# A weight ring of 20 slots in place of 18, biases in four row groups, five turns per loop body

### What does this kernel compute?

```python
def moe(h, w_router, b_router, w1, b1, w2, b2):
    N, D = h.shape                       # 288, 1024
    logits = jnp.dot(h, w_router) + b_router
    top_v, top_i = lax.top_k(logits, TOP_K)
    gates = jax.nn.softmax(top_v, axis=-1)
    ...
    def expert_block(args):
        xb, e = args
        a = jnp.dot(xb, w1[e]) + b1[e]                 # w1: 1024 x 2048
        x_glu = jnp.minimum(a[:, :D_FF], SWIGLU_LIMIT)
        x_lin = jnp.clip(a[:, D_FF:], -SWIGLU_LIMIT, SWIGLU_LIMIT)
        mid = x_glu * jax.nn.sigmoid(SWIGLU_ALPHA * x_glu) * (x_lin + 1.0)
        return jnp.dot(mid, w2[e]) + b2[e]             # w2: 1024 x 1024
    ...                                  # gated sum of the rows of each token
```

### Which lines change?

The ring has 20 slots. A new one lies in `kv_rows`, filled once the key and value rows are stored; the other, `late_slot`, is two pieces of 4 KB a partition that lie 1762 words apart, over the attention bias table (which also holds the norm's gain) and over the routing tables, filled when routing is done. The small tables `prm`, `wr` and `top` move in behind it. The first biases are four row groups of 32 experts by 512 columns in `uni`, in place of 128 rows by 2048 columns of which 32 rows are not zero, so each of the four bias matmuls now contracts over its own 32 rows. The second biases and the last norm's gain move to `kv_rows`. The loop body has five experts written out. Several semaphores of the early stages become one (`xn`).

```diff
 NPIECE = 12
-NSLOT = 18
-TURNS = NSLOT * 2 // NPIECE
+NSLOT = 20
+TURNS = 5
...
 C_ALL = 2146
+APART = C_ALL - C_BP
...
-        con = sb("con", [P, C_ALL])
+        low = sb("low", [P, C_BP + 2 * APART])
+        con = low[:, 0:C_ALL]
+        late_slot = low[:, C_BP:].rearrange("p (m n) -> p m n", m=2)[:, :, 0:D]
+        g_row, routing = late_slot[:, 0, :], late_slot[:, 1, :]
+        low_at = [C_BP + APART + D]
+
+        def low_buf(n):
+            low_at[0] += n
+            return low[:, low_at[0] - n:low_at[0]]
+
...
-        b2_rows = uni[0:3 * NEXP, 8128:8128 + D]
-        g_row = con[:, C_BP:C_BP + D]
+        b1_rows = uni[:, 6464:6464 + 512]
 
...
-        b1_rows = kv_rows[:, :, :, :].rearrange("p a t n -> p (a t n)")[:, 0:2 * DFF]
+        kvr_flat = kv_rows[:, :, :, :].rearrange("p a t n -> p (a t n)")
+        b2_rows = kvr_flat[0:3 * NEXP, 2048:2048 + D]
+        g_last = kvr_flat[:, 2048:2048 + D]
...
         slots = [ring_w[:, n, :] for n in range(8)]
-        slots += [tmp[:, 0:2048], tmp[:, 2048:4096], w_glu.rearrange("p j n -> p (j n)"), mixer[:, 0:2048]]
+        slots += [kvr_flat[:, 0:2048], tmp[:, 0:2048], tmp[:, 2048:4096], w_glu.rearrange("p j n -> p (j n)"), mixer[:, 0:2048]]
         slots += [ring_w[:, n, :] for n in range(8, NPIECE)]
-        slots += [accT.rearrange("p c t -> p (c t)")[:, 0:2048], uni[:, 7392:9440]]
+        slots += [uni[:, 7392:9440], accT.rearrange("p c t -> p (c t)")[:, 0:2048]]
+        slots = [flat.rearrange("p (m n) -> p m n", m=2) for flat in slots] + [late_slot]
...
         par = sb("par", [P, 256])
         ld = sb("ld", [P, 4])
-        prm = sb("prm", [P, 24, NI])
+        prm = low_buf(24 * NI).rearrange("p (k i) -> p k i", k=24)
...
-        wr = sb("wr", [P, J, NEXP])
+        wr = low_buf(J * NEXP).rearrange("p (j e) -> p j e", j=J)
...
-        rt_s = sb("rt_s", [P, 3, 6, NEXP])
-        top = sb("top", [P, 3, 32])
+        rt_s = routing[:, 0:576].rearrange("p (t k e) -> p t k e", t=3, k=6)
+        top = low_buf(3 * 32).rearrange("p (t k) -> p t k", t=3)
         tidx = sb("tidx", [P, 3, 8], U32)
-        oh = sb("oh", [P, 3, 2, TOPK, NEXP])
+        oh = routing[:, 576:960].rearrange("p (t k e) -> p t k e", t=3, k=TOPK)
...
-        put = oh[0:NEXP, 0, 0, :, :]
+        put = oh[0:NEXP, 0, :, :]
...
         def piece(e, k):
             if k < 8:
-                src = I["w_moe1"][0, bass.ds(e, 1), :, :].rearrange("a (q c m) n -> (a c) q m n", q=4, m=2)
+                src = I["w_moe1"][0, bass.ds(e, 1), :, :].rearrange("a (q c m) (g n) -> (a c) q m g n", q=4, m=2, g=2)
                 return src[:, k // 2, k % 2]
-            src = I["w_moe2"][0, bass.ds(e, 1), :, :].rearrange("a (q c m) n -> (a c) q (m n)", q=4, m=2)
+            src = I["w_moe2"][0, bass.ds(e, 1), :, :].rearrange("a (q c m) n -> (a c) q m n", q=4, m=2)
             return src[:, k - 8]
...
             for n in range(8):
                 fill(n)
-            sp.wait_ge(S["b1z"], 1)
-            sp.dma_start(b1_rows[0:NEXP, :], I["b_moe1"][0]).then_inc(S["b1"], 16)
-            sp.wait_ge(S["osel"], 1)
+            sp.wait_ge(S["out"], 16 * 8)
             fill(8)
-            fill(9)
-            sp.wait_ge(S["glu_ps"], 4)
-            fill(10)
-            sp.wait_ge(S["ssq"], 1)
             for t in range(3):
                 sp.dma_start(b2_rows[NEXP * t:NEXP * t + NEXP, :], I["b_moe2"][0]).then_inc(S["b2"], 16)
+            sp.wait_ge(S["osel"], 1)
+            fill(9)
+            fill(10)
+            sp.wait_ge(S["glu_ps"], 4)
+            fill(11)
             sp.wait_ge(S["wo_ps"], 3)
-            for n in range(11, 16):
+            for q in range(4):
+                sp.dma_start(b1_rows[32 * q:32 * q + 32, :].rearrange("p (g n) -> p g n", g=2),
+                             I["b_moe1"][0].rearrange("e (g q n) -> e q g n", g=2, q=4)[:, q]).then_inc(S["b2"], 16)
+            for n in range(12, 18):
                 fill(n)
-            sp.wait_ge(S["h"], 3)
-            sp.dma_start(g_row, I["norm_final_g"].rearrange("(a d) -> a d", a=1).broadcast_to([P, D])).then_inc(S["gff"], 16)
             sp.wait_ge(S["lgT"], 1)
-            fill(16)
+            fill(18)
+            sp.wait_ge(S["cntr"], 1)
+            fill(19)
             sp.wait_ge(S["comb"], 2)
-            fill(17)
+            sp.dma_start(g_last, I["norm_final_g"].rearrange("(a d) -> a d", a=1).broadcast_to([P, D])).then_inc(S["gff"], 16)
...
-            pool.wait_ge(S["out"], 16 * 8)
-            pool.wait_ge(S["pv"], 2)
-            pool.memset(b1_rows, 0.0).then_inc(S["b1z"], 1)
...
-                dve.tensor_copy(pick, bc(ident[:, bass.ds(e, 1)], [P, CAP])).then_inc(S["pick"], 1)
+                dve.tensor_copy(pick, bc(stack[:, bass.ds(e, 1)], [P, CAP])).then_inc(S["pick"], 1)
...
-                stt(x[0:n, t, :], x[0:n, t, :], st[0:n, 66 + t:67 + t], g_row[0:n, :], ALU.mult, ALU.mult).then_inc(S["yfin"], 1)
+                stt(x[0:n, t, :], x[0:n, t, :], st[0:n, 66 + t:67 + t], g_last[0:n, :], ALU.mult, ALU.mult).then_inc(S["yfin"], 1)
...
-            pe.wait_ge(S["b2"], 48)
+            pe.wait_ge(S["b2"], 16 * 7)
...
-            pe.wait_ge(S["b1"], 16)
...
-                def columns(rows, q):
-                    return rows.rearrange("p (g n) -> p g n", g=2)[:, :, NQ * q:NQ * q + NQ]
-
                 def hidden(q):
                     return ps[quarter(q), 2, :].rearrange("p (g n) -> p g n", g=2)
 
                 def first_product(k):
                     pe.wait_ge(landed(turn, k), before + loads(turn, k))
                     for q in range(4):
-                        ins = mm(hidden(q), xe[:, k % 2, quarter(k // 2)], columns(slot(turn, k), q), start=False, stop=(k == 7),
+                        ins = mm(hidden(q), xe[:, k % 2, quarter(k // 2)], slot(turn, k)[:, :, NQ * q:NQ * q + NQ], start=False, stop=(k == 7),
                                  skip_group_check=True)
...
-                            at = D * m + 512 * c
-                            ins = mm(ps[quarter(2 * c + m), 4, :], mt[:, m, quarter(k - 8)], slot(turn, k)[:, at:at + 512], start=(k == 8), stop=(k == 11),
+                            ins = mm(ps[quarter(2 * c + m), 4, :], mt[:, m, quarter(k - 8)], slot(turn, k)[:, m, 512 * c:512 * c + 512], start=(k == 8), stop=(k == 11),
...
                 sum_back(0)
+                pe.wait_ge(S["pick"], n + 1)
                 pe.wait_ge(S["xs"], n + 1)
                 for m in range(2):
                     ins = tp(ps[:, 3, P * m:P * m + P], xs[:, m::2], ident)
                 ins.then_inc(S["xeT_ps"], 1)
-                pe.wait_ge(S["pick"], n + 1)
                 for q in range(4):
-                    mm(hidden(q), pick, columns(b1_rows, q), start=True, stop=False, skip_group_check=True)
+                    mm(hidden(q), pick[quarter(q), :], b1_rows[quarter(q), :].rearrange("p (g n) -> p g n", g=2), start=True, stop=False, skip_group_check=True)
```

More of the change, by code:

```diff
@@ L260, in decoder_step @@
         names = """x con prm win0 win1 wglu wout late gff kload0 kload1 vload0 vload1 vload2 vload3 out ss ms
-            rt xn rows dt prmT exps red crev xT_ps xT_d xT_a proj proj_ev fdone bT_ps bT bu bu_used bus_ps
+            rt xn dt prmT exps red xT_ps xT_d xT_a proj proj_ev bT_ps bT bu bu_used bus_ps
             hlo g1 hhi yps bus hs ysps yS_ready kvr_ps kvr qbd s_ps nm ex pn pt_ps pt o_ps aT kt_ps ktA ktD kown
@@ L264, in decoder_step @@
             wo_ps x2 ss3 ms3 rt3 hs3 h hT_ps lg rout gates posps cntr gT_ps gT b2ps chain_v chain_p
-            gex ysv b1z b1 b2 etab_p etab_v gmx con_rest sc osel o_ev yfin
+            gex ysv b2 etab_p etab_v gmx con_rest sc osel o_ev yfin
             sel selg pick gath xs xeT_ps xe hid glin sgm swc midr selT_ps selT mt_ps mt out_ps y comb acc
@@ L774, in _ @@
             tt(st_out[0:NI, 0, :].rearrange("p (g n) -> p g n", g=2), par[0:NI, 0:P].rearrange("p (g n) -> p g n", g=2), dtb, ALU.mult)
-            tt(st_out[0:NI, 1, :].rearrange("p (g n) -> p g n", g=2), par[0:NI, P:2 * P].rearrange("p (g n) -> p g n", g=2), dtb, ALU.mult).then_inc(S["rows"], 1)
+            tt(st_out[0:NI, 1, :].rearrange("p (g n) -> p g n", g=2), par[0:NI, P:2 * P].rearrange("p (g n) -> p g n", g=2), dtb, ALU.mult).then_inc(S["xn"], 1)
             dve.wait_ge(S["gmx"], 16)
@@ L804, in _ @@
             tt(cT[:, 0, :].rearrange("p (b n) -> p b n", b=4), ps[:, 2, :].rearrange("p (b n) -> p b n", b=4), gm4, ALU.mult)
-            stt(cT[:, 1, :].rearrange("p (b n) -> p b n", b=4), ps[:, 3, :].rearrange("p (b n) -> p b n", b=4), -1.0, gm4, ALU.mult, ALU.mult).then_inc(S["crev"], 1)
+            stt(cT[:, 1, :].rearrange("p (b n) -> p b n", b=4), ps[:, 3, :].rearrange("p (b n) -> p b n", b=4), -1.0, gm4, ALU.mult, ALU.mult).then_inc(S["xn"], 1)
             dve.wait_ge(S["exps"], 1)
@@ L837, in _ @@
                 ins = tt(dst(1), s4(0)[rows], s4(1)[rows], ALU.add)
-            ins.then_inc(S["fdone"], 1)
+            ins.then_inc(S["xn"], 1)
```

(9 more changed lines are left out.)

### What did one profiled run look like?

How to read it: one execution, slowest core, us unless ns; L and a number is a source line. 1 busy time by engine, 2 the same in 40 slices (tenths; PEclk the granted TensorE clock), 3 DMA queues, 4 the chain that set the end, 5 groups by cost and what they waited for, 6 DMA issues and landing times.

```text
span 1337.0 us, 25940 instructions
## 1 busy us (share of the span) xinstructions
PE 1151.3 (86%) x8837; PEld 450.1 (34%) x8838; DVE 575.9 (43%) x1306; ACT 223.2 (17%) x428; POOL 82.1 (6%) x189
## 2 busy tenths in 40 slices
PE   5998878979888998989898985998989878988984
PEld 4765544433222332323232321233333222332321
DVE  5999744444233344334333422243334233343433
ACT  3103423111111111111111111011111110111112
POOL 2278200000000000000000000000000000000000
PEclk9999899959999999989999999899999989999997
DMA  8416683840999969995999999969996999699993
GB/s 244 159 62 193 211 309 135 301 186 0 390 422 421 422 263 424 422 422 225 424 421 422 421 423 421 422 278 422 422 418 246 422 422 416 285 422 422 422 420 138
DMA packets 77999, 445.26 MB, mean 333 GB/s; under 512 B 16592, under 2 KB 17424, under 8 KB 26736
## 3 DMA queue, kind: packets, MB, share of 16 engines
q1 hardware_dynamic: 77968, 444.87, 82.4%
HBM read 442.33 MB, written 2.51 MB: 333 GB/s over the span
## 4 chain that ended last, share of the span: by engine, by line
PE 56%; DVE 11%; DMA 10%; issue 8%; SPq 6%; DVEq 5%; ACT 1%; POOL 0%; ACTq 0%
PE ps L1531 21%; PE ps L1517 10%; SPq L447 6%; PE ps L1547 5%; PE ps L1540 5%; DMA uni<-in_w_moe_dram 4%; DMA ring<-in_w_moe_dram 4%; PE ps L1559 3%; PE ps L1432 2%; DMA mixer<-in_w_moe_dram 2%; PE ps L1555 1%; PE ps L1572 1%; DVEq L311 1%; DVEq L303 1%; DVEq L315 1%
## 5 line engine op out<-in xcount | busy, mean ns | idle before, releaser
L1531 PE MATMUL ps<-ring,uni 128*32 128x512 f32 x2496 | 286.4, 595 | 9.4 <-DMA ring<-in_w_moe_dram 9.1
L1100 DVE TENSOR_TENSOR x<-x,ps 128x1024 f32<-128x1024 f32 x158 | 186.7, 1208 | 9.9 <-PE ps L1517 7.5
L1517 PE MATMUL ps<-uni 64*128 64x512 f32 x624 | 174.0, 664 | 4.5 <-issue 3.2
L1121 DVE TENSOR_SCALAR uni<-ps 128x256 f32<-128x256 f32 x51 | 21.7, 425 | 338.4 <-PE ps L1531 338.4
L1547 PE MATMUL ps<-uni 128*32 128x256 f32 x1224 | 87.3, 424 | 76.3 <-issue 55.0
L1531 PEld LDWEIGHTS ps<-ring,uni 128*32 128x32 f32 x2496 | 80.0, 110 | 200.0 <-issue 178.2
L1540 PE MATMUL ps<-ring,uni 128*32 128x512 f32 x768 | 90.1, 597 | 23.1 <-DVE uni L1130 16.5
L730 ACT ACTIVATE uni<-uni 128x256 f32<-128x256 f32 x51 | 21.2, 416 | 514.8 <-DVE uni L1121 514.8
L1517 PEld LDWEIGHTS ps<-uni 64*128 64x128 f32 x624 | 55.0, 199 | 101.8 <-issue 95.4
L1547 PEld LDWEIGHTS ps<-uni 128*32 128x32 f32 x1224 | 39.6, 118 | 139.1 <-issue 92.7
L730 ACT ACT_TABLE_LOAD x51 | 65.4, 1283 | 81.7 <-issue 81.4
(11 more groups left out here) (356 smaller groups left out, 1169.3 us busy)
## 6 DMA issues: line engine op xcount, KB each, us to landing
ring<-in_w_moe_dram SPq DMA_DIRECT2D x258, 1024.0 KB, 19.8
tmp<-in_w_moe_dram SPq DMA_DIRECT2D x42, 1024.0 KB, 21.3
w_glu<-in_w_moe_dram SPq DMA_DIRECT2D x21, 1024.0 KB, 24.2
mixer<-in_w_moe_dram SPq DMA_DIRECT2D x21, 1024.0 KB, 24.8
accT<-in_w_moe_dram SPq DMA_DIRECT2D x21, 1024.0 KB, 24.1
uni<-in_w_moe_dram SPq DMA_DIRECT2D x21, 1024.0 KB, 25.5
ring<-in_w_in_dram SPq DMA_DIRECT2D x4, 2048.0 KB, 13.8
ring<-in_cache_k_dram SPq DMA_DIRECT2D x8, 1024.0 KB, 5.2
```

The lines of the kernel that those rows point to most:

```text
L1100: tt(rows(t), rows(t), ps[0:TILES[t][1], b0:b0 + 2, :], ALU.add).then_inc(S["acc"], 1)
L1517: ins = mm(ps[:, b0 + c, :], selT[rows, P * t:P * t + P], y[rows, :], start=True, stop=True)
L1531: ins = mm(hidden(q), xe[:, k % 2, quarter(k // 2)], columns(slot(turn, k), q), start=False, stop=(k == 7), skip_group_check=True)
```

### How long did it take before?

| what | value |
|---|---|
| measured time, median of 3 | 1331.16 us |
| the profiled execution's own time | 1338.79 us |
| its span | 1337.0 us |
| TensorE busy, matmuls | 1151.3 us (86%) |
| DMA, share of 16 engines' span | 82.4% |
| loads of w_moe pieces | 384, 1024 KB each |
| L1559 (first biases) | 408 matmul instructions of 128x512, 54.9 us, 611 ns each |
| a pass's eight L1559 instructions at 373.76 us | 1.06 us |
| TensorE's idle ended by DMA: from 340 to 480 us | 1.9 + 1.3 + 0.6 us |
| the same: the last piece, at 1313.44 us | 1.13 us |
| granted clock from 830 to 840 and from 840 to 850 us | 0.66 and 0.87 |
| loads of w_in, 2 KB pieces in memory, from 30 to 45 us | 385 to 392 GB/s |
| last expert load before the loop (uni), issued | 291.43 us |
| first refill issued | 335.04 us |

### What was predicted before the run?

DMA was taken to bound runs of single-pass experts, TensorE's passes most of the rest. Episodes around 830, 1100 and 400 us and the last piece gave 5.0 + 5.0 + 3.8 + 1.1 = 15 us; forecast 1316 us, range 1305 to 1327.

### Did it help?

Faster: a run takes 1.0% less time than it did.

The change makes the kernel 1% faster: a median of 1319.66 us after and 1332.95 us before, each of 7 runs on one chip; the ratio is 0.990, with a 95% interval of 0.9884 to 0.9917. One of the seven runs before, of 1510.05 us, was a slow one; the ratio is of the fast runs. The profiled execution took 1320.45 us, its span 1318.7.

What follows compares the result with a forecast made beforehand.

Steps and rivals of the forecast that it cites:

- a deeper ring pays once per hungry episode: Expert stream: two more slots let the DMA run 5.0 us further ahead, once per episode, never more than it lost.
- The slots' gain: Expert stream: 5.0 + 5.0 + 3.8 + 1.1 = 15 us from two more ring slots.
- The first episode: Hunger around 400 us: counted at its 3.8 us of waits.
- The end: Last piece of all: TensorE's wait of 1.1 us for it, counted as gain.
- the row groups cost nothing: First-bias matmuls, 1.06 us a pass: with 32 rows instead of 128 they still stream 512 columns, so nothing counted.
- The sum: Three hungry episodes and the last piece: 5.0 + 5.0 + 3.8 + 1.1 = 15 us faster.
- the loop body was worth nothing: Expert loop: fewer loop ends and a longer body taken as nought, give or take 3 us.
- the forecast way to a slower kernel: Five-turn body: instruction waits at each new expert, 1 us at 32 experts, ending at 1348 us; over 2% slower 0.04.
- The moved early loads and tables: Before the experts: moved loads end in a stretch where the queue is idle; no gain or cost counted.
- the slot in pieces of 4 KB: New ring slot in two pieces: may lose a tenth of a microsecond each time it is loaded.

### Why the prediction came out right

**The main cause.** The kernel became 13.3 us faster because two more slots let the weight loads run two pieces of 2.48 us further ahead of TensorE, 5 us for each stretch in which a run of single-pass experts drains the ring until TensorE waits for pieces (a hungry episode). With the two slots taken out (and the loop body back at three experts) the kernel took 1339.67 us, 20.0 more than with them. The same step in kernels whose first biases contract over all 128 rows again, and not in four row groups of 32, was 1333.95 against 1319.21 us, 14.7. With 15 slots and the change's own loop the kernel took 1389.82 us.

**That a deeper ring pays once per hungry episode** held. By the starts of the passes, the three hungry episodes around 400, 830 and 1100 us gave 5.3, 4.9 and 5.0 us between 18 and 20 slots, and 4.9, 4.7 and 4.6 with full-row biases; idle stretches of the DMA with no hunger between them were not shortened.

**The slots' gain: 15 us forecast, 20.0 measured with row groups and 14.7 with full rows.** Two terms of the forecast were too small. The first episode was priced at its 3.8 us of recorded waits, and returned 5.3 and 4.9. One reason is that a pass that waits also loses time that no wait records: before, the eight matmuls behind the wait at 403.79 us took 1.94 us where such a group takes 1.06, and the next group 2.71 instead of 1.99, at a granted clock of 0.78 from 405 to 410 us. The end was priced at 1.1 us, the wait for the last piece. Between the profiled executions before and after the change it gave 4.9. TensorE's timeline of the kernel before, at the end:

```profile
1309.52 2.78 PE L1540 MATMUL ps<-ring,uni 128*32 128x512 f32 x24 [0.52 <-DVE uni L1130]
1313.44 1.06 PE L1540 MATMUL ps<-ring,uni 128*32 128x512 f32 x8 [1.13 <-DMA ring<-in_w_moe_dram]
1317.71 1.32 PE L1517 MATMUL ps<-uni 64*128 64x512 f32 x4 [3.21 <-issue]
1320.34 3.79 PE L1517 MATMUL ps<-uni 64*128 64x512 f32 x8 [1.31 <-DVE x L1100]
```

and of the kernel after:

```profile
1296.23 3.64 PE L1545 MATMUL ps<-ring,uni 128*32 128x512 f32 x32 [0.52 <-DVE uni L1141]
1301.10 1.13 PE L1526 MATMUL ps<-uni 64*128 64x512 f32 x4 [1.23 <-ACT uni L746]
1303.55 1.99 PE L1526 MATMUL ps<-uni 64*128 64x512 f32 x8 [1.32 <-DVE x L1111]
```

Before, the last product waits 1.13 us for its piece. Behind it TensorE stands idle for 3.21 us in which it waits for nothing that the profile shows (1.23 us after), and the last group takes 3.79 us instead of 1.99. The granted clock averaged 0.63 from 1312 us on, against 0.76 from 1297 us on after; the group's 1.9-fold time is about the ratio of the two levels, 2.4 and 1.2 GHz. How much the end gives depends on whether its last piece comes late. With 18 slots, the rest of the change and full-row biases it came late too (1.36 us of waiting, then 3.14 and 3.79), and from the start of the last pass to the end took 42.4 us. With 18 slots and row groups it came in time, and that stretch took 38.3. With 20 slots it took 36.6 and 36.5. So the end gave 1.6 to 5.9 us.

**The step that failed: that the row groups cost nothing.** The forecast let the first biases contract over 32 rows in place of 128 for nothing. The bias matmuls were counted at their own time, which did stay (1.06 us a pass). But the first product behind them now starts 0.11 us later, 0.99 us after the first bias matmul and not 0.88, and a pass that nothing holds up takes 17.58 us where it took 17.45. This follows the row groups in seven kernels, in second passes over one expert: nearly always 17.57 to 17.60 us in the three with them, 17.44 to 17.47 in the four without. Over 51 passes it could be 6.6 us. With 18 slots, putting all 128 rows back took the kernel from 1339.67 to 1333.95 us, the time of the kernel before; with 20 slots the same step gave 0.5 us, within its noise, and 4.4 us from the first pass to the last in the profiled executions, so what the row groups cost the kernel after is open. The Trainium skill, "TensorEngine Tiling (Array Packing)", section "Key Properties", says that changing the tiling mode drains TensorE. The gap of 0.11 us stands just where 32-row tiles give way to 128-row tiles, and the trace agrees with that; no run here shows what happens inside the array.

**The sum, 15 us faster against 13.3 measured, was in part luck.** With the row groups kept, the slots gave 5 us more than forecast, and at 18 slots the row groups had cost 5.7: two errors that cancel. With full rows the slots gave 14.7, the sum forecast though not by its terms (three episodes of nearly 5, 5.9 at the end, and some 5 lost elsewhere), and at 20 slots the row groups then cost nothing that the times show. The two ways to split the change differ by some 4 to 5 us, and the intervals of the four ratios together leave about 6 us open (an estimate from these intervals), so how much cancelled is not known. What the profiles show in every kernel is the 0.13 us a pass and the 5 us an episode.

**That the loop body was worth nothing, and the forecast way to a slower kernel.** Five experts in the body cost little: 19 packets on the instruction queue against 17. At five of the six loop ends the pass that ends there is longer by at most 0.6 us. Around the one at 938 us two passes together are 1.7 us longer than before, in part from a lower clock, and 1.5 and 1.9 us longer in the two other kernels with five. But the feared mechanism shows with six. With six experts in the body of the kernel before, it took 1354.43 us instead of 1334.22: 57 packets instead of 17, and passes of 25.4 to 26.4 us instead of 20.3 at the first three of four loop ends, 5 to 6 us each, and 1.7 at the fourth, which is hungry anyhow. That is 18 us, where the measured time rose by 20.2. The feared cost was put at every new expert; it comes at loop ends alone. The Trainium skill, "Runtime: NRT & Kernel Launch", section "Instruction fetch mechanics", says that TensorE's instruction memory holds 2048 instructions and is filled in blocks of 16 KiB of 256 instructions, and that a taken branch whose target is outside the current window of two such blocks waits for a fetch by DMA. The 0.93 MB in 57 packets, 16 KB each, agree with the block. A pass has 147 matmuls and as many weight loads, so an estimate is 882 instructions for a body of three experts, 1470 for five and 1764 for six, branches and waits not counted. The window does not agree: bodies of three and five are longer than the 512 instructions of two blocks as well, and their jumps back show no such packets and no such passes. The measurement decides: here the step lies above five experts and not at two blocks. The size of the memory is not shown.

**The moved early loads and tables** were counted as nothing, and were, within 3 us: with 18 slots and full-row biases, all else of the change kept, the kernel took 1333.95 us against 1333.72 before. Nor did the slot in pieces of 4 KB slow the stream: 420 to 421 GB/s from 488 to 607 and from 623 to 861 us.

### What carries over to other kernels?

In a stream that alternates between compute-bound and transfer-bound stretches, one more buffer is worth its transfer time once for each cycle from full ring to empty ring, so count the cycles and not the total of waits; a small total of recorded waits understates it. Here that held for two slots more; with three fewer, further experts went hungry and the kernel took 1389.82 us in place of 1339.67. Matmuls that change the number of rows of the array they use can delay the full-row matmul behind them, so price the neighbour and not only the packed group (0.13 us a pass here). When loop bodies are unrolled further, look at the packets of the instruction queue and at the first pass behind each loop end: here five experts in a body showed no more packets to speak of and at most 2 us around one loop end, and six cost 5 to 6 us at a loop end.

### What did the runs show of the hardware that was not expected?

- Behind bias matmuls in four 32-row tiles the next full-height matmul started 0.11 us later than behind full-height ones (0.99 against 0.88 us from start to start), although both groups of bias matmuls take 1.06 us.
- A loop body of six experts in place of three raised the packets of the instruction queue from 17 to 57, where five left them at 19, and put 3.01 us of unexplained waiting in the middle of a group of 24 matmuls.
- Single passes vary by 1.5 to 1.6 us with the granted clock: passes of 18.9 to 19.1 us stand among ones of 17.5 (20 slots, full-row biases), two of them at a mean granted clock of 0.91 and 0.92 against 1.00. Most begin with a gather group of up to 2.79 us instead of 1.50. It makes two profiled executions differ by several us in places that the change does not touch.
